# Sample-state loops in two groups of four, retention steps placed anew

## The diff under test

The loops over the sample states in `gx` and `ro` are cut after four sequences. The other four become steps `gy` and `rx`, with half a product between; `gw` of heads 0 and 2 follows `gy` into the middle of a product, while `gw` of heads 1 and 3 stays behind the same product as before. `rx` takes over the second part of `ro` (the state of the prompt) as well. The retention steps and two of the GLA norms get other places, and of the last y products `y1` of 7 now comes before `y2` of 6.

```diff
-        (6, 0): [("gu", 0), ("gt", 0), ("rope", 1)], (6, 1): [("go", 0), ("gx", 0), ("gw", 0), ("rope", 2)],
+        (6, 0): [("gu", 0), ("gt", 0), ("rope", 1)], (6, 1): [("go", 0), ("gx", 0), ("rope", 2)],
         (7, 0): [("gw", 1), ("b", 1), ("rope", 3)], (7, 1): [("ex", 1), ("rope", 4)],
         (8, 0): [("kt", 1), ("gs", 1), ("rope", 5)], (8, 1): [("gu", 1), ("gt", 1), ("rope", 6)],
-        (9, 0): [("go", 1), ("gx", 1), ("gw", 2), ("rope", 7)], (9, 1): [("gw", 3), ("v", 4), ("gsq", 0)],
+        (9, 0): [("go", 1), ("gx", 1), ("rope", 7)], (9, 1): [("gw", 3), ("v", 4), ("gsq", 0)],
...
-        (11, 0): [("v", 7)],
-        (11, 1): [("gn", 2), ("gsq", 3)],
-        (12, 0): [("gn", 3), ("rsq", 0)],
-        (12, 1): [("ro", 1), ("rw", 1), ("sl", 0), ("sl", 1), ("sl", 2), ("y1", 0), ("y1", 1)],
-        (13, 0): [("rs", 2), ("rp", 2), ("y1", 2)],
-        (13, 1): [("ro", 2), ("rw", 2), ("rsq", 2), ("sl", 3), ("sl", 4), ("sl", 5), ("y1", 3), ("y2", 1), ("y2", 2)],
-        (14, 0): [("rs", 3), ("rp", 3), ("ri", 2), ("y2", 3), ("y1", 4)],
-        (14, 1): [("rn", 3), ("sl", 6), ("sl", 7), ("ri", 3), ("y2", 5), ("y1", 6), ("y2", 6), ("y1", 7), ("y2", 7)],
+        (11, 0): [("rx", 0), ("rw", 0)],
+        (11, 1): [("gn", 2), ("rk", 1), ("gsq", 3), ("gi", 2)],
+        (12, 0): [("rp", 1), ("ro", 1), ("gi", 3)],
+        (12, 1): [("rk", 2), ("rs", 2), ("sl", 0), ("sl", 1), ("sl", 2), ("y1", 0), ("y1", 1)],
+        (13, 0): [("ro", 2), ("y1", 2)],
+        (13, 1): [("rn", 1), ("rk", 3), ("rsq", 2), ("ri", 1), ("sl", 3), ("sl", 4), ("sl", 5), ("y1", 3), ("y2", 1)],
+        (14, 0): [("rn", 2), ("ro", 3), ("ri", 2), ("y2", 2), ("y2", 3), ("y1", 4)],
+        (14, 1): [("rn", 3), ("sl", 6), ("sl", 7), ("ri", 3), ("y2", 5), ("y1", 6), ("y1", 7), ("y2", 6), ("y2", 7)],
     }

     within = {
-        (10, 1): [("rk", 0), ("gi", 0)], (11, 0): [("rs", 0), ("rp", 0), ("gi", 1)],
-        (11, 1): [("ro", 0), ("rw", 0)], (12, 0): [("rk", 1), ("gi", 2)],
-        (12, 1): [("rs", 1), ("rp", 1), ("gi", 3)],
-        (13, 0): [("rn", 0), ("rk", 2), ("rsq", 1), ("ri", 0)],
-        (13, 1): [("rn", 1), ("ri", 1), ("y2", 0)],
-        (14, 0): [("rn", 2), ("rk", 3)],
-        (14, 1): [("ro", 3), ("rw", 3), ("rsq", 3), ("y1", 5), ("y2", 4)],
+        (7, 0): [("gy", 0), ("gw", 0)], (9, 1): [("gy", 1), ("gw", 2)],
+        (10, 1): [("rk", 0), ("rs", 0), ("gi", 0)], (11, 0): [("rp", 0), ("ro", 0), ("gi", 1)],
+        (11, 1): [("v", 7)], (12, 0): [("gn", 3), ("rs", 1), ("rsq", 0)],
+        (12, 1): [("rx", 1), ("rw", 1)],
+        (13, 0): [("rn", 0), ("rp", 2), ("rsq", 1), ("ri", 0)],
+        (13, 1): [("rx", 2), ("rw", 2), ("y2", 0)],
+        (14, 0): [("rs", 3), ("rp", 3)],
+        (14, 1): [("rx", 3), ("rw", 3), ("rsq", 3), ("y1", 5), ("y2", 4)],
     }
...
+        def sample_states(h, sequences):
+
+            for b in sequences:
+                t = slice(DEC_SEQ * b, DEC_SEQ * (b + 1))
+                small(bank(("ro", h), 1)[:, t], s0r[h % 2][:, b, :], rqs[:, t], start=False, stop=b == DEC_BATCH - 1)
+
...
-                for b in range(DEC_BATCH):
+                for b in range(4) if k == "gx" else range(4, DEC_BATCH):
...
-                for b in range(DEC_BATCH):
-                    t = slice(DEC_SEQ * b, DEC_SEQ * (b + 1))
-                    small(bank(s, 1)[:, t], s0r[h % 2][:, b, :], rqs[:, t], start=False, stop=b == DEC_BATCH - 1)
+                sample_states(h, range(4))
+            elif k == "rx":
+                h = s[1]
+                s = ("ro", h)
+                sample_states(h, range(4, DEC_BATCH))
                 aux_wait_drained(pe, ("rp", h))
                 pe.wait_ge(rqd_ready, h + 1)
```

More of the change, by code:

```diff
@@ L781, in _ @@
                 run(gla_out(2 * p + 1)[:, 0:SEQ], bank(s, 1), ACT.Copy, drained_sem(s))
-            elif k == "gx":
+            elif k == "gy":
+                s = ("gx", s[1])
                 aux_wait_filled(act, s)
@@ L810, in _ @@
                 run(swp[half:P, :], qk[0:half, i, :], ACT.Copy, swapped)
-            elif k == "ro":
+            elif k == "rx":
+                s = ("ro", s[1])
                 aux_wait_filled(act, s)
@@ L1553, in _ @@
                               done=filled_sem(s) if i and c == NC - 1 else None)
-            elif k == "gx":
+            elif k in ("gx", "gy"):
                 p = s[1]
[L1556 to L1563, removed]
+                s = ("gx", p)
+                if k == "gx":
+                    aux_wait_drained(pe, ("gt", p))
+                    pe.wait_ge(s0g_in, 16 * (p + 1))
+                    pe.wait_ge(qbs_ready, 2 * p + 2)
+                    aux_take(pe, s)
+                    for i in range(2):
+                        h = 2 * p + i
+                        small(bank(s, 0)[:, NS * i:NS * (i + 1)], vgs[:, DV * h:DV * (h + 1)], gss[i][:, :], start=i == 0,
+                              stop=False)
                 out = bank(s, 0)[:, 0:2 * NS].rearrange("p (h t) -> p h t", h=2)
-                for b in range(DEC_BATCH):
+                for b in range(4) if k == "gx" else range(4, DEC_BATCH):
                     t = slice(DEC_SEQ * b, DEC_SEQ * (b + 1))
```

## The program it belongs to

```python
n = rmsnorm(x, ln1); proj = n @ w_in          # q, k, v, g of both branches, gates
o_r, s_ret_new = chunked_gated_linear(rq, rk, rv, log_g, s_ret)
y_r = (group_rmsnorm(o_r, g_ret) * silu(rg)) @ w_ret_out
o_g, s_gla_new = chunked_gated_linear(gq, gk, gv, log_a, s_gla)
y_g = (group_rmsnorm(o_g, g_gla) * silu(gg)) @ w_gla_out
mix = sigmoid(m_r) * y_r + sigmoid(m_g) * y_g
h = x + mix @ w_o
# ConvFFN: h + (gelu(dwconv(u)) * v) @ w_down, then the final rmsnorm
...
# inside chunked_gated_linear, the part that reads and updates a state
o = einsum(scores, vi) + einsum('bhid,bhdv->bhiv', q_dec, S)
S_new = exp(b_last) * S + einsum('bhjd,bhjv->bhdv', k_tail, vi)
```

## Baseline

| what | before |
| --- | --- |
| median of 3 runs | 873.21 us |
| profiled execution, its span | 871.78 us, 870.0 us |
| TensorE matmul busy | 854.2 us, 98% of the span |
| VectorE, ScalarE, GpSimd busy | 454.8, 331.1, 119.5 us |
| mean granted TensorE clock | 0.991 |
| granted clock at 150 to 165 us | 0.89 |
| granted clock at 235 to 245, 245 to 255, 255 to 265 us | 0.83, 0.96, 0.86 |
| chain that ended last | TensorE 95%, of it the products of L1370 86% |

### Its profile

How to read it: one execution, slowest core, us unless ns; L and a number is a source line. 1 busy time by engine, 2 the same in 40 slices (tenths; PEclk the granted TensorE clock), 3 DMA queues, 4 the chain that set the end, 5 groups by cost and what they waited for, 6 DMA issues and landing times.

```text
span 870.0 us, 16293 instructions
## 1 busy us (share of the span) xinstructions
PE 854.2 (98%) x6814; PEld 843.6 (97%) x6814; DVE 454.8 (52%) x518; ACT 331.1 (38%) x402; POOL 119.5 (14%) x174
## 2 busy tenths in 40 slices
PE   7999999999999999999999999999999999999996
PEld 7999999999999999999999999999999999999996
DVE  4473596668986534445456554555554552313322
ACT  5553353323435222222435544344444443223232
POOL 3020061432320000000001211122222220000000
PEclk9999999999989999999999999999999999999998
DMA  8342233323322233321221323223123221232302
GB/s 255 100 121 74 77 107 104 121 64 101 100 96 83 69 98 97 96 94 51 97 96 50 100 93 96 96 96 96 56 89 96 96 70 64 85 98 86 94 1 103
DMA packets 73327, 79.83 MB, mean 92 GB/s; under 512 B 3953, under 2 KB 70725, under 8 KB 73250
## 3 DMA queue, kind: packets, MB, share of 16 engines
q1 hardware_dynamic: 70468, 70.41, 25.1%
q0 software_dynamic: 2656, 8.27, 2.9%
q10 hardware_dynamic: 160, 0.53, 0.2%
HBM read 73.22 MB, written 5.97 MB: 91 GB/s over the span
## 4 chain that ended last, share of the span: by engine, by line
PE 95%; DVE 1%; ACT 1%; DMA 1%; issue 0%; SPq 0%; DVEq 0%; ACTq 0%
PE mm L1370 86%; PE ax L1389 7%; PE ax L1394 2%; DMA x_nat<-in_x_prompt 1%; DVE wlo L972 1%; ACT whi L675 0%; PE mm L1382 0%; DVE grs L982 0%; PE mm L1389 0%; ACT nhi L675 0%; DVE ysil L1211 0%; ACT yhi L675 0%; ACT tail_nat L675 0%; DVE ylo L1216 0%; DVE y_nat L1342 0%
## 5 line engine op out<-in xcount | busy, mean ns | idle before, releaser
L1370 PE MATMUL mm<-nhi,whi 128*128 128x272 f32 x1408 | 296.8, 292 | 1.9 <-DVE gsig L978 1.3
L1370 PE MATMUL mm<-nhi,wlo 128*128 128x272 f32 x1408 | 292.8, 290 | 0.0
L1370 PE MATMUL mm<-nlo,whi 128*128 128x272 f32 x1408 | 292.6, 290 | 0.0
L1370 PEld LDWEIGHTS mm<-nhi,whi 128*128 128x128 f32 x1408 | 223.4, 190 | 4.6 <-issue 2.0
L1370 PEld LDWEIGHTS mm<-nlo,whi 128*128 128x128 f32 x1408 | 223.3, 190 | 0.0
L1370 PEld LDWEIGHTS mm<-nhi,wlo 128*128 128x128 f32 x1408 | 221.7, 190 | 0.0
L972 DVE TENSOR_TENSOR wlo<-raw,whi 128x2048 fp32r<-128x2048 f32 x63 | 145.5, 2310 | 109.8 <-ACT whi L675 109.8
L675 ACT ACTIVATE whi<-raw 128x2048 fp32r<-128x2048 f32 (+1 forms) x68 | 123.2, 1811 | 158.8 <-PE mm L1370 156.9
L1370 PE MATMUL mm<-ghi,whi 128*128 128x272 f32 x352 | 75.2, 289 | 0.0
L1370 PE MATMUL mm<-ghi,wlo 128*128 128x272 f32 x352 | 74.9, 289 | 0.0
L1370 PE MATMUL mm<-glo,whi 128*128 128x272 f32 x352 | 74.6, 288 | 0.0
(11 more groups left out here) (254 smaller groups left out, 956.5 us busy)
## 6 DMA issues: line engine op xcount, KB each, us to landing
raw<-in_w_up SPq DMA_DIRECT2D x44, 512.0 KB, 4.0
raw<-in_w_in SPq DMA_DIRECT2D x42, 512.0 KB, 4.7
raw<-in_w_down SPq DMA_DIRECT2D x20, 512.0 KB, 3.7
raw<-in_w_o SPq DMA_DIRECT2D x8, 512.0 KB, 4.0
x_nat<-in_x_prompt SPq DMA_DIRECT2D x4, 512.0 KB, 6.9
s0r<-in_state_ret POOLq DMA_DIRECT2D x4, 512.0 KB, 5.3
out<-s0r POOLq DMA_DIRECT2D x4, 512.0 KB, 3.5
raw<-in_w_ret_out SPq DMA_DIRECT2D x4, 512.0 KB, 3.5
```

The source lines that it names most:

```text
L1370: ins = pe.matmul(mm[:, 2 * j + a, 0:HALF], w, x[:, kx, HALF * a:HALF * (a + 1)], start=first and n == 0 and m == 0, stop=last and n == le ...
```

## On the chip

Run time went up by 0.73%.

The changed kernel takes 879.86 us (median of 6 runs, 877.83 to 881.66), the kernel before 872.98 us (872.16 to 875.27): a ratio of 1.0073, 95% interval 1.0053 to 1.0092, so 6.9 us more. The time lies 0.9 us above the predicted range.

A forecast was written before the change was run, and what follows sets the result against it. TensorE, busy 98% of the span, was taken as the bound: 873.2 + 5.6 (gvm) - 2.5 (clock) - 1.0 (y order) + 0.6 (switches, retention) = 875.9, placed at 875.2 us, range 871.0 to 879.0.

The forecast's parts named there:

- tighter retention steps: Retention: tighter steps, together with six more switches between small and large matmuls, add perhaps 0.6 us.
- the 0.5 us wait: Retention steps: they might lose their own 0.5 us wait, taking the best case below 870.5 us.
- The wait for gvm: GLA: GpSimd's 5.7 us refill covered by only 12 pairs, 3.0 us; TensorE stops about 2.8 us, twice, +5.6 us.
- The clock: TensorE: cutting sample-state loops saves some of three clock dips worth about 5.1 us; 2 to 3 us gained.
- The y order: Last y products: y1 of 7 ahead of y2 of 6 takes about 1 us off the 1.27 us gsig stop.
- The strongest way to the other side: All three dips go, none new, gvm refills faster, two 2 us stops: 870.8 us; faster by over 0.3% had chance 0.17.

The follow-up runs named there:

- The retention part alone: Changed kernel with gy and gw right behind gx again, keeping the new retention steps and y order, against the kernel before: 877.33 us, ratio 1.0048.
- the GLA part alone: Only gy and gw of heads 0 and 2 moved mid-product, retention steps and y products as before, against the kernel before: 874.92 us, ratio 1.0030.

## Looking back

### Why the prediction was wrong

**The main cause was missed.** The kernel is slower because TensorE stands still for VectorE in the retention, 6.2 us in five stops: three for the emptied banks of `rk` (rks, 3.6 us) and two for the score products of `rs` (rss, 2.6 us). The prediction named tighter retention steps, but gave them and all switches together 0.6 us, without following VectorE's list. The steps `rk` of heads 1 to 3 were moved from the middle of a product to the end of a unit, and there VectorE has the split of later weights (the computation of their low part) first: up to 1.3 us of waiting for ScalarE and 2.3 to 3.0 us of work, while TensorE asks for the banks after only half a product and one small step. Where the split took 2.97 and 2.69 us in place of 2.28 us, GpSimd's product for `rqd` ran beside its beginning. The `rss` stop of 2.2 us is the same list further on: split, keys, the 3.5 us reciprocal of a norm and three more operations stand ahead of `rs` of head 3. Moving three splits behind these steps, with every matmul in its place, removed all five stops and took the kernel from 879.86 to 871.96 us. The retention part alone, with the GLA as before, kept the 6.2 us of stops and took 877.33 us, 4.4 us more than before.

The 0.6 us was too small for busy time as well. In the profiled runs the dips of the clock cost 3.4 us less than before, but TensorE's busy time fell by only 1.4 us. With the three splits moved it was 1.1 us lower still at the same dip, so that part goes with the stops. The last 0.9 us may be the added switches between small and large matmuls, which no run separates. And the 0.5 us wait that the prediction gave to the retention steps is not theirs: before, it is TensorE's wait for ScalarE's osq at the last norm, near 857 us.

**The wait for gvm was right in kind and twice too large.** Forecast were two stops of 2.8 us, since GpSimd needs 5.7 us for the refill and half a product covers only 3.0 us. Measured were two of 1.3 us; the GLA part alone cost 1.9 us, with stops of 3.1 us in its profiled run. The cover was right. The refill (four operations of GpSimd) took 4.2 us:

```profile
114.66 1.33 POOL L539 CAST gv<-vgs 32x128 fp32r<-32x128 f32 x1 [13.24 <-PE ax L1392]
116.05 0.29 POOL L541 CAST gv<-vgs 32x128 fp32r<-32x128 f32 x1
116.42 0.45 POOL L543 TENSOR_TENSOR gv<-vgs,gv 32x128 fp32r<-32x128 f32 x1
116.95 1.89 POOL L545 TENSOR_TENSOR gvm<-gv,c 96x1024 fp32r<-96x1024 f32 x1
```

Before, the last took 2.26 us and the two in the middle 0.78 and 1.13 us, and the rope products of VectorE lay beside the 1.13 and the 2.26 us (the 0.78 us ended just ahead of them, and its length is not explained):

```profile
112.03 0.71 DVE L1160 TENSOR_TENSOR rsn<-swp,sinT 128x544 f32<-128x544 f32 x1
112.66 0.98 DVE L1161 TENSOR_TENSOR qk<-qk,cosT 128x544 f32<-128x544 f32 x1
113.67 2.31 DVE L1163 TENSOR_TENSOR qk<-qk,rsn 128x544 f32<-128x544 f32 x1
```

In the changed kernel VectorE has done these before the refill begins, in 0.72 us each. Even the 4.2 us are not free of a neighbour, since a VectorE product runs beside the first cast:

```profile
114.62 1.22 DVE L1141 TENSOR_TENSOR s0g<-s0g,ebp 64x1024 f32<-64x1024 f32 x1 [0.73 <-PE ax L1392]
```

That cast takes 1.33 us here, and 0.28 us at 218.12 us, for a tile of the same size with no such product beside it. The Trainium skill, "GPSIMD Engine Reference", section Specifications, says that GpSimd shares its SBUF interfaces with VectorE and that the two get in each other's way when VectorE's instruction has two inputs in SBUF. The trace agrees: the three rope products and this one are of that kind, and the third rope product is stretched from 0.72 to 2.31 us beside the 2.26 us of GpSimd. A duration read from a row held that row's neighbour too.

**The clock: the size about right, the reason not shown.** Forecast was a gain of 2 to 3 us, because cut sample-state loops should save some dips. The profiled run of the changed kernel shows dips of 1.8 us where the one of before shows 5.2 us, 3.4 us less. Over all runs the mean granted clock was 0.992 in the changed kernel (six runs) and 0.990 before (25 runs); 0.002 x 876 us = 1.8 us is an estimate of the gain from these. That the cuts did it is not shown. The one dip that is left begins between 108 and 109 us, at the end of the first half of a cut GLA loop (107.53 to 108.59 us), where the kernel before had a clock of 1.00. With the retention loops run whole at the new places the kernel took 884.13 us, with dips of 6.6 us in the retention. But the two parts of the change alone, one with whole and one with cut retention loops, were granted nearly the same on average over ten runs each, 0.9905 and 0.9903, and the one with cut loops had 0.89 from 240 to 285 us in its profiled run. The Trainium skill, "TensorE: Matmul & The Clock Gate", section What's actually happening, says that the clock follows how busy TensorE has been lately, and that the place where it changes differs from run to run. The six runs of the changed kernel agree in so far as their mean clocks differ, 0.988 to 0.995; where it changed is known for one of them only. No run here tells apart how much of a dip is due to small matmuls and how much to a stop.

**The y order came out as forecast.** About 1 us was expected from `y1` of 7 ahead of `y2` of 6; the stop of 1.3 us for gsig is gone from every run with the new order, and was still 1.3 us in the one with the GLA part alone, which keeps the old order. No run changed this order by itself.

**The sum came near the range by two errors of opposite sign.** 3.0 us too much for gvm hid half of the missing 6.2 us. The strongest way to the other side that was named, all dips gone and gvm stops of 2 us, half happened: the stops were shorter still, and one dip stayed. The way that decided, waits for VectorE in the retention, was not on the list.

### What to carry to other kernels

When a step moves in a list that several engines walk, the question is what stands ahead of it on the engine that answers it, not only how many matmuls cover it: here work with a whole unit of slack stood ahead of work with half a product of slack. Put the result that the bottleneck asks for first on the helping engine and the preparation of later weights behind it; here that alone was worth 7.9 us at an unchanged order of matmuls. A tightened cover should be priced with the helper's list as it will be then, since its durations change with their neighbours as well.

### What the runs showed of the hardware that was not expected

The same four GpSimd operations took 5.7 us where VectorE's rope products ran beside them and 4.2 us where these had ended earlier; even then the first cast took 1.33 us beside another VectorE product of two SBUF tensors, and 0.28 us with none. One of the VectorE products took 2.31 us in place of 0.72 us. And one and the same kernel on one core was granted a mean TensorE clock of 0.988 to 0.995 in six runs, over which its time moved by 3.8 us, more than half of the effect under study.
